# Even output product: loads of z and the attention output of chunk 0, and z's activation, moved from the product's block into the end of the scan's block

## What was changed

The load of z and of the attention output for chunk 0 is issued by SyncE at the end of the scan's block, once the scan's scaled inputs are all made (x_scaled) and the sums of the first twelve steps (tiles 0 to 5) are done, since the targets lie over xs_a. ScalarE applies silu to z of chunk 0 as its last work of the scan's block. The same two loads and two activations no longer stand at the start of the product's block. Chunks 1 and 2 are handled as before, and the two helpers move to where both blocks can call them.

```diff
--- before.py
+++ after.py
@@ -1253,6 +1253,16 @@
                 nc.vector.tensor_tensor(GB[:, t, d, :, :], PS[:, x % 2, 0:256].rearrange("p (g i) -> p g i", g=2),
                                         const(way[d][0]).unsqueeze(1).broadcast_to((P, 2, P)), ALU.mult).then_inc(cb_masked.sem, 1)
 
+        def gate_in(sp, c):
+            sp.dma_start(ZH[c][:, :, :], z_spill[:, c, :, :]).then_inc(gate_loaded[c].sem, 16)
+            sp.dma_start(NL[c][:, :, :], yna_spill[:, c, :, :]).then_inc(gate_loaded[3 + c].sem, 16)
+
+        def gate_silu(act, c, half):
+            if half == 0:
+                act.wait_ge(gate_loaded[c].sem, 16)
+            z = ZH[c][:, 4 * half:4 * half + 4, :]
+            act.activation(z, z, ACT.Silu).then_inc(gate_act.sem, 1)
+
         prep_bank = (4, 7)
 
         with nc.Block() as block:
@@ -1643,6 +1653,9 @@
                     rows_in(sp, n - 1)
                     pairs_in(sp, n)
                 rows_in(sp, NS - 1)
+                sp.wait_ge(x_scaled.sem, x_scaled.at(NU))
+                sp.wait_ge(chunk_summed.sem, chunk_summed.at(12))
+                gate_in(sp, 0)
                 sp.wait_ge(state_out.sem, 32)
 
             @block.gpsimd
@@ -1709,6 +1722,8 @@
                 for n in range(2, NS):
                     inter_exp(act, n)
                     weights_exp(act, n)
+                for half in range(2):
+                    gate_silu(act, 0, half)
 
             @block.vector
             def _(dve):
@@ -1872,10 +1887,6 @@
                         sp.dma_start(xk[:, :, c * TC:(c + 1) * TC],
                                      x_spill.rearrange("p (k t) -> p k t", k=KD)[:, :, c * TC:(c + 1) * TC]).then_inc(x_in[c].sem, 16)
 
-                    def gate_in(c):
-                        sp.dma_start(ZH[c][:, :, :], z_spill[:, c, :, :]).then_inc(gate_loaded[c].sem, 16)
-                        sp.dma_start(NL[c][:, :, :], yna_spill[:, c, :, :]).then_inc(gate_loaded[3 + c].sem, 16)
-
                     def x_again(n):
                         a, b = x_thirds[n]
                         sp.dma_start(xk[:, a:b, :], xT.rearrange("p (k t) -> p k t", k=KD)[:, a:b, :]).then_inc(x_in[n].sem, 16)
@@ -1885,14 +1896,13 @@
                             out_weights(sp, kk, n)
                         x_back(0)
                     else:
-                        gate_in(0)
                         for n in range(3):
                             out_weights(sp, kk, n)
                         x_again(0)
-                        gate_in(1)
+                        gate_in(sp, 1)
                         x_again(1)
                         x_again(2)
-                        gate_in(2)
+                        gate_in(sp, 2)
                     for n in range(3 if l == 0 else 4, NW):
                         out_weights(sp, kk, n)
                         if l == 1 and n in (10, 18):
@@ -2123,12 +2133,6 @@
                         src = Y[:, k, :] if k < 6 else y3[:, k - 6, :]
                         act.activation(y_high(kk, c, k), src[:, c * TC:(c + 1) * TC], ACT.Copy).then_inc(mix_high.sem, 1)
 
-                    def gate_silu(c, half):
-                        if half == 0:
-                            act.wait_ge(gate_loaded[c].sem, 16)
-                        z = ZH[c][:, 4 * half:4 * half + 4, :]
-                        act.activation(z, z, ACT.Silu).then_inc(gate_act.sem, 1)
-
                     def gate_square(c, half):
                         act.wait_ge(gated.sem, 2 * c + half + 1)
                         act.activation(ZH[c][:, 4 * half:4 * half + 4, :], YL[c][:, 4 * half:4 * half + 4, :], ACT.Square)\
@@ -2151,8 +2155,6 @@
                         for k in range(KD):
                             split_high(0, k)
                     else:
-                        gate_silu(0, 0)
-                        gate_silu(0, 1)
                         for k in range(4):
                             attn_split(0, k)
                         gate_square(0, 0)
@@ -2169,8 +2171,8 @@
                             out_unit(n + NB - 1)
                         if l == 0 and c < 2:
                             if b == 0:
-                                gate_silu(c + 1, 0)
-                                gate_silu(c + 1, 1)
+                                gate_silu(act, c + 1, 0)
+                                gate_silu(act, c + 1, 1)
                             elif b < 3:
                                 gate_square(c + 1, b - 1)
                             if b < 4:
```

## The program it belongs to

```python
def ssd_branch(z, xbc, dt_raw, ...):
    ...
    y = y_f + flip(y_b) + d_skip.astype(f32).reshape(SSD_GROUPS, SSD_RPG, 1) * xs
    y = y.reshape(b, L, SSD_INNER).astype(z.dtype)
    y = rmsnorm(y * jax.nn.silu(z), norm_g)
    ...

# even layer
mp = jnp.concatenate([ctx_attention(q, k, v), y_ssd], axis=-1) @ w_out_even[e]
ms = jnp.concatenate([y_na, y_ssd], axis=-1) @ w_out_even[e]
# then x + gate * m, and the squared-ReLU MLP
```

## Where the time went without the edit

| what | value |
| --- | --- |
| median of 3 runs | 3358.68 us (3357.12 to 3359.14) |
| profiled execution | 3353.39 us, span 3351.6 us |
| granted TensorE clock, mean over the span | 0.971 |
| busy share of the span: PE, DVE, ACT, POOL | 95%, 59%, 31%, 18% |
| the product's lines on the chain that ended last (L1960, PE) | 1% |
| the MLP's lines on that chain (L1990, PE) | 23% |

### Its profile

The page is one execution under the profiler, slowest core; times in us unless marked ns, Lnnn a source line. Parts: engine busy times, 40 slices in busy tenths (PEclk is TensorE's granted clock), DMA queues, the critical chain, the costliest instruction groups (busy, mean ns, idle before and its releaser), DMA issues. The chain is left out here.

```text
span 3351.6 us, 48819 instructions
## 1 busy us (share of the span) xinstructions
PE 3181.9 (95%) x18820; PEld 2944.8 (88%) x18820; DVE 1986.7 (59%) x3339; ACT 1047.7 (31%) x2110; POOL 601.1 (18%) x596
## 2 busy tenths in 40 slices
PE   6998999989799999999999799999989999999997
PEld 5665888976699999999999688888889999999996
DVE  5996663569768445545545775654475545545545
ACT  2213553557654211211111332222342221111112
POOL 0013111125343110110110013222231110110111
PEclk7999999989899999999999899999999999999998
DMA  6660121153532111111111212221341111111111
GB/s 256 240 249 32 52 63 53 63 152 73 217 114 88 38 45 44 38 44 44 38 44 32 86 55 70 62 65 51 99 139 38 38 45 44 38 44 44 38 44 63
DMA packets 162155, 258.02 MB, mean 77 GB/s; under 512 B 19820, under 2 KB 135764, under 8 KB 156876
## 3 DMA queue, kind: packets, MB, share of 16 engines
q1 hardware_dynamic: 161996, 255.86, 23.1%
HBM read 231.67 MB, written 24.15 MB: 76 GB/s over the span
## 5 line engine op out<-in xcount | busy, mean ns | idle before, releaser
L1990 PE MATMUL PS<-Y,WH 128*128 128x384 f32 x3072 | 781.6, 335 | 3.1 <-issue 3.1
L1990 PE MATMUL PS<-AHL,WH 128*128 128x384 f32 x3072 | 780.7, 334 | 0.1
L2409 DVE SCALAR_TENSOR_TENSOR XT<-PS,MOD,XT 128x384 f32<-128x384 f32 (+2 forms) x1024 | 493.7, 513 | 228.1 <-PE PS L1990 225.7
L1990 PEld LDWEIGHTS PS<-Y,WH 128*128 128x128 f32 x3072 | 555.7, 188 | 4.5 <-issue 4.2
L1990 PEld LDWEIGHTS PS<-AHL,WH 128*128 128x128 f32 x3072 | 554.5, 188 | 1.8 <-DVE XT L2409 0.7
L1990 PE MATMUL PS<-Y,WL 128*128 128x384 f32 x1536 | 513.7, 334 | 0.0
L1990 PE MATMUL PS<-AHL,WL 128*128 128x384 f32 x1536 | 513.1, 334 | 0.0
L2388 DVE TENSOR_TENSOR AHL<-SQ,AHL 128x384 fp32r<-128x384 f32 x192 | 165.3, 861 | 424.1 <-ACT AHL L2105 424.1
L2309 POOL TENSOR_TENSOR SQ<-RT 128x384 f32<-128x384 f32 x192 | 178.8, 932 | 1322.4 <-ACT RT L2100 1303.0
L2094 ACT ACTIVATE WH<-WU 128x1024 fp32r<-128x1024 f32 x128 | 135.5, 1059 | 730.1 <-DMA WU<-in_wff 730.1
L1990 PEld LDWEIGHTS PS<-Y,WL 128*128 128x128 f32 x1536 | 288.9, 188 | 0.0
(11 more groups left out here) (387 smaller groups left out, 5038.8 us busy)
## 6 DMA issues: line engine op xcount, KB each, us to landing
WU<-in_wff SPq DMA_DIRECT2D x128, 512.0 KB, 3.7
XT<-in_wmod SPq DMA_DIRECT2D x13, 2048.0 KB, 10.0
F<-in_wmod SPq DMA_DIRECT2D x9, 2048.0 KB, 8.4
OWR<-in_wslots SPq DMA_DIRECT2D x24, 768.0 KB, 4.4
PW<-in_wslots SPq DMA_DIRECT2D x24, 512.0 KB, 4.4
OWOR<-in_wslots SPq DMA_DIRECT2D x24, 512.0 KB, 3.6
conv_wu<-in_wslots SPq DMA_DIRECT2D x20, 512.0 KB, 4.6
EB<-cum_rows SPq DMA_DIRECT2D x36, 256.0 KB, 4.2
```

What stands on the lines that cost most here:

```text
L1990: mm = nc.tensor.matmul(out, wt(w), x, start=(n == 0 and i == 0), stop=(n == len(terms) - 1 and i == 2))
L2409: ins = nc.vector.scalar_tensor_tensor(out=x, in0=PS[:, 3 + j % 4, a - c * TC:e - c * TC], scalar=MOD[:, l, 40 + b, cond:cond + 1], in1=x, ...
```

## Forecast, written ahead of the run

The prediction took a chain from z's load through silu, gating, squares and gate_sum to the product as the bound: 9.1 us sooner less a 1.3 us stall, 3358.7 - 7.8 = 3350.9, given as 3351.0 us, range 3348.5 to 3354.5.

## Timing with the edit

About level: a run takes 0.21% less time than it did.

The changed kernel took 3349.14 us (median of 10 runs, 3346.43 to 3351.59) beside 3356.01 us (10 runs, 3353.16 to 3360.11) for the kernel before: ratio 0.9979, 95% interval 0.9969 to 0.9988.

What follows compares the result with a forecast made beforehand.

Steps and rivals of the forecast that it cites:

- a gain of 7.8 us: At the product block's start: 9.1 us sooner less a 1.3 us TensorE stall, net 7.8 us; the MLP takes the same time.
- That the scan can hide the work: At the scan's end: z there at about 860.4, table load and silus done near 864, before the block's end at 868.3.
- 8.0 us at the gating and 9.1 us at the first square: At the block's start: VectorE gates at 868.3 instead of 876.31; first square at about 870.1 instead of 879.21.
- Weight unit 3 comes 5.6 us sooner: In the full DMA queue: taking 2.36 MB out of the backlog brings unit 3, copied at 906.83, only 5.6 us sooner.
- TensorE stalls 1.3 us on unit 3: In the product: 9.1 us sooner, less 5.6 for unit 3 and 2.2 of slack after its split, leaves a 1.3 us stall.

## Review

### Why the prediction was right, and where a step was mis-sized

The prediction was 3351.0 us (3348.5 to 3354.5), from a gain of 7.8 us, with 0.72 on faster by over 0.2%. Measured were 3349.14 against 3356.01 us (0.9979, 0.9969 to 0.9988), and on another occasion 3351.25 against 3355.57 us (0.9987, 0.9978 to 0.9995). The first is 0.21% and just over the line of 0.2%, the second 0.13% and below it. The forecast time was counted from 3358.7 us, the median of three runs, where ten runs gave 3356.01: from there the same gain would have given 3348.2, and the forecast 3351.0 is too high by 1.9 us because the base was 2.7 too high and the gain 0.9 too large.

**The main cause** is the chain at the block's start. Before, every engine entered the block and then waited for z: VectorE gated at 8.03 us after the block's first load and ScalarE's first square came at 10.93. With load and silu done under the scan's end they come at 0.04 and 1.98 us. Of these 8.9 us the stage keeps 6.1 to 6.5: the MLP's first matmul came at 190.14 us after the block's first load before, and at 183.64 and 184.02 us in two profiles of the changed kernel. With the loads alone moved, and silu left at the block's start, the first square came at 5.72 us and the MLP at 187.04 us, 3.1 us sooner; the other 3.0 us, against the profile with 184.02, came with silu. This split rests on one profiled execution of each kernel.

**That the scan can hide the work: right.** I forecast z's presence at 860.4 and the silus' end near 864, against a block start at 868.3. They ended at 865.83 against 870.26, a margin of 4.4 us as reckoned. The table load took 1.28 us; the Trainium skill, "ScalarE: Activation LUTs", section "What ACT_TABLE_LOAD costs", gives about 1283 ns for each, and the trace agrees. The scan's end was not held up: 12.94 us from ScalarE's last exponentials to the block's first load, 12.93 before.

**8.0 us at the gating and 9.1 us at the first square: right.** Measured 8.0 and 8.95. (A small slip: 868.3 and half of 3.43 us make 870.0 for the first square, not 870.1, so the terms themselves give 9.2.)

**Weight unit 3 comes 5.6 us sooner: mis-sized, it was 4.56** (its copy at 33.99 us after the block's first load instead of 38.55). I had taken the 2.36 MB out of the backlog and kept all else. But weight unit 4 is issued when TensorE ends the first output pair, and that moment now lies ahead of unit 3's landing: 29.15 us after the block's first load in one profile of the changed kernel and 31.20 in the other, with unit 3 copied at 33.99 and 33.98. With the loads alone moved, the same loads stood ahead of unit 3, but TensorE was later, unit 4 was issued at 34.67 us, and unit 3 had already been copied at 33.25. These are the two issues of unit 4, in the changed kernel and then with the loads alone moved (block's first load at 870.26 and 869.39):

```profile
899.41 0.33 SPq L1826 DMA_DIRECT2D OWR<-in_wslots  x1
```

```profile
904.06 0.33 SPq L1824 DMA_DIRECT2D OWR<-in_wslots  x1
```

So unit 4 accounts for about 0.7 of the 1.0 us by which the step was missed; the rest stays open. The bytes agree: summed over windows of 3 us, the queue of the changed kernel moved about 13.3 MB from the block's first load to unit 3's copy, and the loads up to unit 3 are 12.6 MB, so most of unit 4's 0.79 MB is among them. The Trainium skill, "DMA: Bandwidth & Descriptors", section "Queues, rings and completion order", says that each DMA engine takes descriptors in ring order, yet completion is not first in, first out over the issuing engine's DMAs. That is in line with a later load's bytes moving before an earlier one is complete; here unit 3 was still ready first (ScalarE copied it at 33.99 us and unit 4 at 37.58).

**TensorE stalls 1.3 us on unit 3: the right mechanism, too small, and not in every execution.** In the first profile of the changed kernel the wait was 1.96 us. The measured terms add up to it: the product went on 8.87 us sooner and unit 3 came 4.56 us sooner, and in the kernel before TensorE reached unit 3 about 2.5 us after its split (2.2 in the forecast): the split ended at 910.11 and the load that SyncE issues when TensorE ends unit 2 went out at 912.59. That makes 8.87 - 4.56 - 2.5 = 1.8 us. In the second profile, whose product started 1.34 us later and ran its first 6 us at a granted clock of 0.61 instead of 0.73, TensorE did not wait for the split at all. A second wait, of 0.70 and 0.72 us in the two profiles, I had left out: in ScalarE's program the squares of chunk 1 stand behind the copy of unit 3, so they were late, and with them the sum that TensorE takes between the second and third output pair. From the point where the product goes on to the MLP it took 166.65 us in the first profile and 165.69 in the second, instead of 164.28, so 2.37 and 1.41 us were given back, not 1.3. With chunk 2's 2.36 MB issued behind unit 4, unit 3 was copied at 29.47 us, neither wait occurred and that stretch was 164.67 us, 1.0 less than in the changed kernel with equally slow clock (165.69), which had only the wait for the sum. The same reordering in the kernel before left the MLP's start at 190.14 us and the time at 1.0006 (0.9996 to 1.0015). So in this stage the queue costs something only because the product starts sooner.

**What the sum left out: the granted clock.** gate_sum(0), TensorE's sum of the squares of chunk 0, starts after an idle time of 5 to 14 us, at the lower level, 1.2 GHz (granted clock 0.52 in the 3 us around its start in the changed kernel, 0.50 before). It lasted 6.92 us in one profile and 8.32 us in another of the very same kernel, which moved the product's start by 1.34 us. At the MLP 0.38 us were left of that: unit 3 was copied at 33.98 and 33.99 us in both, so the later start took the place of the wait for its split. The medians gave 6.9 and 4.3 us on the two occasions, the stage's own rows 6.5 and 6.1, all below the 7.8 forecast. Profiled spans can't decide this: the second profile of the changed kernel had a span of 3353.6 us, above the 3351.6 of the kernel before, having come to the block 8.16 us later, and nearly all of that (8.0 us) was there 347 us ahead of the block.

### What to carry to other kernels

When several engines enter a stage together and the first thing they do is wait for a load, the load and the function behind it can be hidden under the stage before, once the memory that they overwrite is free and that engine is idle at its end. The gain is read at the stage's end and not at the chain's start: list the loads that stay in the queue, note which of them are issued sooner because the product is sooner, and see whether the next weights still land in time. Compare such small changes by times from a landmark inside the stage, as executions drift by more than the gain elsewhere.

### What the runs showed of the hardware that I had not expected

TensorE's time at the lower clock level after the same idle time is not the same in each execution. In two profiles of the changed kernel gate_sum(0) started 3.50 and 3.51 us after the block's first load, after idle times of 5.05 us both. In the first the spacing of its weight loads fell from 0.64 us at about 3.2 us after its start, in the second at about 5.9 us; the matmuls took 6.92 and 8.32 us. These are windows of the first 6 us of the product, in the first and then in the second profile (granted clock 0.73 and 0.61):

```profile
887.25:893.25 6.00, 6.00 (x26) 5.96 (x27) 5.73 (x7) 2.78 (x6) 3.90 (x4) 0.73 1.03 437
```

```profile
894.77:900.77 6.00, 6.00 (x22) 5.96 (x23) 5.73 (x7) 2.77 (x6) 3.90 (x4) 0.61 0.99 423
```

The Trainium skill, "TensorE: Matmul & The Clock Gate", section "What's actually happening", says that the same kernel shows a different number of slow matmuls from run to run; these two profiles agree, and here the difference is 1.4 us in gate_sum(0) alone. The odd layer's first product shows the same again: after an idle time of 18.4 us in all three, it ran at the lower level for 4.9 us in the kernel before and in the second profile of the changed kernel, and for some 3 us in the first.
